# A two-layer decoder trunk: two more blocks a layer as seven products, with the sums, low parts and additions merged

## The chip, the cores and the metric

One core of a Trainium2 chip. The metric is the device time of one execution, in microseconds (us). TensorE multiplies matrices, VectorE and ScalarE work on elements, GpSimd (POOL) does small jobs and issues some DMAs, SyncE (SP) issues the weights' DMAs.

## The reference

Two layers, 256 tokens, width 2048, all float32. Each layer projects the tokens (`w_in`, 5632 columns), mixes them by heads, projects back (`w_out`), adds the residual and normalises; then the channel mixer:

```python
y = mixer_sublayer(x, w_in[l], lbs[l], a_norm_w[l], c_sinks[l], w_out[l], cos, sin)
x = layer_norm(ALPHA * x + y, ln1_g[l], ln1_b[l])
y = conv_ffn(x, w_gate[l], w_up[l], conv_w[l], conv_b[l], w_down[l])   # (silu(conv(x@w_gate)) * (x@w_up)) @ w_down
x = layer_norm(ALPHA * x + y, ln2_g[l], ln2_b[l])
```

The change touches the last product, `h @ w_down[l]`: h is 256 x 5632, `w_down[l]` is 5632 x 2048.

## The kernel before

**Splitting.** Each float32 operand is split into a high part in the fast format fp32r and a low part, the rest. A product of two operands is three TensorE products: high by high, high by low, low by high. The weights come in groups of 256 rows by 512 columns (512 KB) through a ring of six slots: SyncE loads `raw`, ScalarE copies it to `whi` (`split_hi`, L651), VectorE subtracts to `wlo`, which lies over `raw` (`split_lo`, L922). A slot is loaded anew once TensorE has used the group that was in it. In most of the kernel a group is twelve products of 512 columns (two row tiles, two tiles of tokens, three products): `rows_times_group`, L1394 to L1396.

**Down projection.** `w_down` has 22 pairs of row tiles and four column chunks of 512. The columns are taken in two halves of two chunks. Nine (pair, half) blocks of a layer are not done as two groups but as a *set* of seven products after Winograd: pairs 0 to 4 in the first half, 0 to 3 in the second. A set takes 7 x 3 = 21 products (L1558 to L1560) where two groups take 24. The rest are groups: 70 a layer (`DOWN`), of which the first 34 are the first half. `SETS_AT` says after which group TensorE does each set.

What a set needs:

- four weight blocks B11, B12, B21, B22 of 128 x 512 in `sraw`. SyncE issues the two loads (L480) in its own queue behind a later group's load, and waits there until the last set's products have read the slots. The differences T1 = B12 - B11, T3 = B22 - B12, T2 = B22 - T1, T4 = B21 - T2 are VectorE's (`set_sum`, L1051 to L1057, one instruction each);
- their seven high parts `shi` (ScalarE, `set_high`, L735, seven instructions) and low parts `slo` (VectorE, `set_low`, L1066, seven instructions). `slo` lies over `sraw`, so all sums come first;
- the matching forms S1 to S4 of the hidden tiles, made once a pair in the first half: `form_sums` (L1023 to L1032) and `form_low` (L1037, L1039) on VectorE, `form_high` on ScalarE.

**The order on the engines.** Each engine runs its program in order. VectorE's for the down projection is

```python
for n in range(DOWN):
    split_lo(layer, 0, BASE_DOWN + n)
    if n in (3, 5):
        up(layer, NC_FF - 1, (n - 3) // 2)
    if n in (5, 7):
        hidden_lo(layer, NC_FF - 1, (n - 5) // 2)
    set_steps(layer, n)
```

so step n begins with the low part of group n, and what `set_steps` puts into step n stands ahead of the low part of group n + 1. `hidden_lo` is L1208 (its high part on ScalarE, `hidden_hi`, L722, at steps 4 and 6). For a set after group a, step a - 1 has the forms' sums, step a T1, T3 and the forms' low parts, step a + 1 T2, T4 and the seven low parts. ScalarE's program has the same shape: `split_hi`, its own `set_steps`, `hidden_hi`, and in layer 1 from step 62 (`GB_AT`) one `gain_or_bias` (L708) a step: six rows of the last norm's gain and bias copied into PSUM banks, the first three into banks that the seven products used.

**After a half.** The results lie in eight PSUM banks. VectorE adds two banks by `y_chunk` (L984) at the third step after the last set, then the product banks to the residual `xres` in eleven additions (`add_products`, L1000 and L1003) over the next three steps, frees the banks and takes the statistics (L1014).

**The end of a layer.** The last five groups are done by `skewed_end`: first all five for the first 128 tokens (six products each), then for the others, so that the norm of the first can begin. For the first pass VectorE's low part of a group must be there every six products.

Of the kernel before, what the change touches and what calls it, by code (L numbers as in the profile page):

```python
# [25 lines left out]
ALPHA = (2 * DEPTH) ** 0.25  # L26
# [3 lines left out]
P = 128  # L30
# [12 lines left out]
SETS_AT = ((9, 14, 19, 24, 29), (42, 46, 50, 54))  # L43
# [7 lines left out]
SET_STEP = [a - 1 for a in SET_AFTER]  # L51
# [3 lines left out]
SUM_ORDER = ("T1", "T3", "T2", "T4")  # L55
LAST_READ = (4, 2)
SLOT = {"B11": 0, "B12": 1, "T3": 1, "B21": 2, "B22": 3, "T1": 4, "T2": 5, "T4": 6}
TARGET = (0, 2, 4, 7, 5, 6, 1)
SUMS = (((4,), (4, 6, 5)), ((4, 6, 7), (4, 6, 7, 5)))
# [9 lines left out]
LAYER_FILLS = GROUPS // RING  # L69
# [155 lines left out]
GB_AT = 62  # L225
# [5 lines left out]
def program(nc, x, x_t, w_in, lb_t, a_norm_w, c_sinks, w_out, ln1_g, ln1_b, w_gate, w_up, par_t,  # L231
# [4 lines left out]
    with ctx:  # L236
# [20 lines left out]
        forms = nc.alloc_sbuf_tensor_at("forms", [P, 3 * PREPARED + 1, 2, P], F32R, offset=mix_at)  # L257
# [24 lines left out]
        hT = nc.alloc_sbuf_tensor_at("hT", [P, FT, 2, SEQ], F32R, offset=arena_base)  # L282
        lnb1 = nc.alloc_sbuf_tensor_at("lnb1", [P, 2, D_MODEL], F32,
# [123 lines left out]
        def third_form(pair):  # L407

            if pair < len(SETS_AT[1]):
                return hT[:, GK * pair, :, P:SEQ]  # L410
            return forms[:, 3 * PREPARED + pair - len(SETS_AT[1]), :, :]

        def operand(pair, name):
# [3 lines left out]
            if name in ("S1", "S2", "S4"):  # L417
                return forms[:, 3 * pair + ("S1", "S2", "S4").index(name), :, :]
# [10 lines left out]
        def _(sp):  # L429
            def load(w, layer, moving, n, row, col):  # L430

                s = (moving + n) % RING
# [7 lines left out]
            for layer in range(DEPTH):  # L440
# [27 lines left out]
                for n in range(DOWN):  # L468
                    c, _, pair = down_group(n)
                    load(w_down, layer, 0, BASE_DOWN + n, pair * GK, c * CW)  # L470
                    if n - RING in SET_LOAD:
# [4 lines left out]
                        for kk in (1, 0):  # L476
# [3 lines left out]
                            sp.dma_start(sraw[:, 2 * kk:2 * kk + 2, :].rearrange("p s n -> p (s n)"),  # L480
# [157 lines left out]
        def _(act):  # L638
# [6 lines left out]
            def split_hi(layer, moving, n):  # L645

                s = (moving + n) % RING

                act.wait_ge(raw_in[s], layer * (LAYER_FILLS * 16) + ((moving + n) // RING + 1) * 16)
# [1151 lines left out]
```

## Time and profile before

| | us |
|---|---|
| runs | 2212.05, 2212.76, 2212.78 (median 2212.76) |
| profiled execution | 2212.4, its span 2210.4 |
| TensorE busy | 2196.4 |
| VectorE busy | 1527.7 |
| ScalarE busy | 1074.7 |
| GpSimd busy | 244.1 |

Times are from the start of the span. Busy is the time in which an engine had at least one instruction under way. TensorE's products overlap: one is shown as 0.39 us long, the next starts earlier. "Idle before" and a releaser say what ended an engine's idle time. The granted clock (PEclk) is TensorE's, 1.00 at full speed.

### The profile page before, as it was taken

Reading aid. Unit: us, or ns where it says so; the run is one execution under the profiler, and the core shown is the slowest. Engines: PE = TensorE matmul, PEld = TensorE weight load, DVE = VectorE, ACT = ScalarE, POOL = GpSimd, SP = SyncE. Lnnn points to the kernel's source line nnn. Section 1 sums busy time; section 2 is a strip of 40 time slices with the busy share of each in tenths; the row PEclk is TensorE's granted clock in tenths of the full one; section 3 lists DMA queues with packets and bytes.
Section 4 is the critical chain, followed back from the end, with each engine's and each line's share of the span. In section 5 each row is a group of like instructions: output and inputs, shape, how many; then the busy total and the mean of one; then the engine's idle time right before and its main releaser. Section 6 shows DMA issues by size and latency. Waiting matters only on the chain.

```text
span 2210.4 us, 28611 instructions
## 1 busy us (share of the span) xinstructions
PE 2196.4 (99%) x11370; PEld 1882.4 (85%) x11370; DVE 1527.7 (69%) x2034; ACT 1074.7 (49%) x1405; POOL 244.1 (11%) x250
## 2 busy tenths in 40 slices
PE   9999999999999999999999999999999999999998
PEld 7888888888888888888888888888888888888886
DVE  6655666776666666887785556767866676668877
ACT  5444555444444444544454454554444444445453
POOL 1751000130000000000008410002200000000001
PEclk9999999999999999999999999999999999999999
DMA  8655565666666666666665555656666666666665
GB/s 274 200 163 161 157 214 173 184 190 189 191 190 191 191 191 211 207 193 200 208 195 169 165 162 150 222 173 190 190 189 188 188 189 191 190 213 202 197 201 178
DMA packets 210213, 420.94 MB, mean 190 GB/s; under 512 B 13056, under 2 KB 15136, under 8 KB 209056
## 3 DMA queue, kind: packets, MB, share of 16 engines
q1 hardware_dynamic: 207216, 406.37, 59.0%
q0 software_dynamic: 2432, 12.22, 1.6%
q8 instruction: 90, 1.47, 0.3%
q10 hardware_dynamic: 432, 0.52, 0.1%
q14 instruction: 43, 0.35, 0.0%
HBM read 416.97 MB, written 2.10 MB: 190 GB/s over the span
## 4 chain that ended last, share of the span: by engine, by line
PE 98%; DVE 1%; DMA 0%; ACT 0%; issue 0%; POOLq 0%; POOL 0%; SPq 0%; DVEq 0%
PE ps L1508 29%; PE ps L1512 15%; PE ps L1396 15%; PE ps L1394 15%; PE ps L1395 15%; PE ps L1560 1%; PE ps L1559 1%; PE ps L1558 1%; PE ps L1439 1%; PE ps L1657 1%; PE ps L1631 1%; PE ps L1608 1%; DMA raw<-in_w_in_dram 0%; PE ps L1664 0%; PE ps L1382 0%; PE ps L1677 0%
## 5 line engine op out<-in xcount | busy, mean ns | idle before, releaser
L922 DVE TENSOR_TENSOR wlo<-raw,whi 128x1024 fp32r<-128x1024 f32 x731 | 921.8, 1272 | 500.8 <-ACT whi L651 495.2
L651 ACT ACTIVATE whi<-raw 128x1024 fp32r<-128x1024 f32 x731 | 767.0, 1058 | 714.7 <-DMA raw<-in_w_up_dram 218.5
L1508 PE MATMUL ps<-xT,whi 128*128 128x512 f32 x2816 | 657.3, 390 | 0.0
L1508 PEld LDWEIGHTS ps<-xT,whi 128*128 128x128 f32 x2816 | 522.4, 188 | 104.6 <-ACT qkT L672 0.4
L1394 PE MATMUL ps<-whi,xT 128*128 128x512 f32 x920 | 368.8, 401 | 0.0
L1396 PE MATMUL ps<-whi,xT 128*128 128x512 f32 x920 | 359.1, 390 | 0.0
L1395 PE MATMUL ps<-wlo,xT 128*128 128x512 f32 x920 | 358.2, 389 | 0.0
L1512 PEld LDWEIGHTS ps<-xT,wlo 128*128 128x128 f32 x2816 | 350.5, 192 | 7.5
L1512 PE MATMUL ps<-xT,wlo 128*128 128x256 f32 x2816 | 352.8, 283 | 0.0
L1394 PE MATMUL ps<-whi,hT 128*128 128x512 f32 x552 | 214.7, 389 | 0.0
L1395 PE MATMUL ps<-wlo,hT 128*128 128x512 f32 x552 | 214.7, 389 | 0.0
L1396 PE MATMUL ps<-whi,hT 128*128 128x512 f32 x552 | 214.7, 389 | 0.0
L1396 PEld LDWEIGHTS ps<-whi,xT 128*128 128x128 f32 x920 | 172.7, 188 | 37.1
L1395 PEld LDWEIGHTS ps<-wlo,xT 128*128 128x128 f32 x920 | 173.0, 188 | 34.1
L1394 PEld LDWEIGHTS ps<-whi,xT 128*128 128x128 f32 x920 | 172.9, 188 | 33.5 <-issue 0.2
L386 POOL TENSOR_TENSOR spare<-spare 128x1 f32<-128x1 f32 x6 | 3.0, 502 | 1198.7 <-PE ps L1560 1139.5
L1395 PEld LDWEIGHTS ps<-wlo,hT 128*128 128x128 f32 x552 | 103.6, 188 | 21.6
L1394 PEld LDWEIGHTS ps<-whi,hT 128*128 128x128 f32 x552 | 103.6, 188 | 21.5
L1396 PEld LDWEIGHTS ps<-whi,hT 128*128 128x128 f32 x552 | 103.6, 188 | 21.4
L735 ACT ACTIVATE shi<-sraw 128x512 fp32r<-128x512 f32 x126 | 74.9, 625 | 76.5 <-DMA sraw<-in_w_down_dram 58.3
L520 POOL TENSOR_TENSOR xres<-xres,lnb 128x512 f32<-128x512 f32 x32 | 52.3, 1633 | 323.7 <-PE ps L1512 270.1
L1066 DVE TENSOR_TENSOR slo<-sraw,shi 128x512 fp32r<-128x512 f32 x126 | 77.4, 685 | 0.6
(237 smaller groups left out, 1586.5 us busy)
## 6 DMA issues: line engine op xcount, KB each, us to landing
raw<-in_w_gate_dram SPq DMA_DIRECT2D x176, 512.0 KB, 4.0
raw<-in_w_up_dram SPq DMA_DIRECT2D x176, 512.0 KB, 4.0
raw<-in_w_in_dram SPq DMA_DIRECT2D x175, 512.0 KB, 3.7
raw<-in_w_down_dram SPq DMA_DIRECT2D x140, 512.0 KB, 3.7
raw<-in_w_out_dram SPq DMA_DIRECT2D x64, 512.0 KB, 3.8
sraw<-in_w_down_dram SPq DMA_DIRECT2D x36, 512.0 KB, 5.6
xres<-in_x_dram POOLq DMA_DIRECT2D x4, 512.0 KB, 6.0
lnb<-in_ln_g_dram POOLq DMA_DIRECT2D x2, 1024.0 KB, 7.6
```

The lines of the kernel that those rows point to most:

```text
L520: ins = pool.tensor_tensor(xres[:, t, cols], xres[:, t, cols], lnb1[:, a, cols], (ALU.mult, ALU.add)[a])
L651: act.activation(whi[:, s, :, :], raw[:, s, :, :], ACT.Copy).then_inc(hi_done, 1)
L735: act.activation(shi[:, SLOT[name], :], sraw[:, SLOT[name], :], ACT.Copy).then_inc(set_hi, 1)
L922: dve.tensor_tensor(wlo[:, s, :, :], raw[:, s, :, :], whi[:, s, :, :].bitcast(F32), ALU.subtract)\
L1066: dve.tensor_tensor(slo[:, SLOT[name], :], sraw[:, SLOT[name], :], shi[:, SLOT[name], :].bitcast(F32), ALU.subtract).then_inc(set_lo, 1)
L1394: pe.matmul(ps[:, bank, :], hi, whi[:, s, kk, :], start=start and kk == 0, stop=False)
L1395: pe.matmul(ps[:, bank, :], hi, wlo[:, s, kk, :], start=False, stop=False)
L1396: ins = pe.matmul(ps[:, bank, :], lo, whi[:, s, kk, :], start=False, stop=stop and kk == GK - 1)
L1439: ins = pe.matmul(ps[:, in_banks(0)[t], :], xT[:, GK * j + kk, part, t * P:(t + 1) * P], w[:, j % RING, kk, :], start=False, stop=j == GC ...
L1508: return pe.matmul(ps[:, bank, :], whi[:, s, kk, m * P:(m + 1) * P], xT[:, kt, :, :].rearrange("p a s -> p (a s)"), start=kt == 0, stop=kt ...
L1512: return pe.matmul(ps[:, bank, 0:SEQ], wlo[:, s, kk, m * P:(m + 1) * P], xT[:, kt, 0, :], start=False, stop=False, skip_group_check=True)
L1558: pe.matmul(ps[:, bank, :], hi, shi[:, s, :], start=fresh, stop=False)
```

## The change

One more pair is done as a set in each half: six in the first, five in the second, 11 sets a layer in place of 9, and 66 groups a layer in place of 70. In the first half the sets stand four groups apart, as in the second.

- `SETS_AT` gives the new places; `SUM_STEP` and `FORM_STEP` take the place of `SET_STEP`. For set 0 the sums are at steps 6 and 7, for the others at a and a + 1 as before; the forms' steps are a - 1 and a.
- The slots of `sraw` are put in another order, so that T1 and T3 are one instruction (two slots each) and the seven high and low parts are three instructions each, over runs of 2, 3 and 2 slots (`RUNS`): B21 and B22; T1, B11 and T3; T2 and T4. T2 and T4 stay two instructions.
- The eleven additions after a half become six, some over both tiles of tokens with one bank read twice, some over two chunks. `y_chunk` of a half keeps its step, the third after the last set.
- `gain_or_bias` is called twice a step at steps 62, 63 and 64.
- 362 groups a layer are no multiple of six, so slot and fill count are worked out from the group's number over both layers (`ring_slot`, `ring_fill`), and every use takes them.
- The sixth pair's forms have no room in `forms` and lie behind the hidden tiles (`forms_end`).

```diff
-SETS_AT = ((9, 14, 19, 24, 29), (42, 46, 50, 54))
+SETS_AT = ((8, 12, 16, 20, 24, 28), (39, 43, 47, 51, 55))
...
-SET_STEP = [a - 1 for a in SET_AFTER]
+FORM_STEP = [a - 1 for a in SET_AFTER]
+SUM_STEP = [6] + SET_AFTER[1:]
 PRODUCTS = ("A12", "S4", "A11", "S3", "S1", "S2", "A22")
 FACTORS = ("B21", "B22", "B11", "T3", "T1", "T2", "T4")
 PER_SET = len(FACTORS)
-SUM_ORDER = ("T1", "T3", "T2", "T4")
+SLOT = {"T1": 0, "B11": 1, "B12": 2, "T3": 2, "B21": 3, "B22": 4, "T2": 5, "T4": 6}
+RUNS = ((3, 5), (0, 3), (5, 7))
+RUN_OF = [next(r for r, (lo, hi) in enumerate(RUNS) if lo <= SLOT[name] < hi) for name in FACTORS]
...
-LAYER_FILLS = GROUPS // RING
+def ring_slot(layer, n):
+    return (layer * GROUPS + n) % RING
+def ring_fill(layer, n):
+    return (layer * GROUPS + n) // RING + 1
...
-GB_AT = 62
+GB_AT, GB_STEP = 62, 2
...
+        def three_forms(pair):
+            if 3 * pair + 3 <= KT:
+                return forms[:, 3 * pair:3 * pair + 3, :, :]
+            return forms_end[:, :, :, :]
...
-                            sp.dma_start(sraw[:, 2 * kk:2 * kk + 2, :].rearrange("p s n -> p (s n)"),
+                            sp.dma_start(sraw[:, 2 * kk + 1:2 * kk + 3, :].rearrange("p s n -> p (s n)"),
...
-            def set_high(layer, k, part):
-                for i in ((0, 1), (2, 3, 4), (5, 6))[part]:
-                    name = FACTORS[i]
-                    if i == 0:
-                        act.wait_ge(set_in[1], 16 * set_count(layer, k))
-                    if i == 2:
-                        act.wait_ge(set_in[0], 16 * set_count(layer, k))
-                    if name in SUM_ORDER:
-                        act.wait_ge(set_sums, 4 * (set_count(layer, k) - 1) + SUM_ORDER.index(name) + 1)
-                    act.activation(shi[:, SLOT[name], :], sraw[:, SLOT[name], :], ACT.Copy).then_inc(set_hi, 1)
+            def set_high(layer, k, run):
+                count = set_count(layer, k)
+                if run == 0:
+                    act.wait_ge(set_in[1], 16 * count)
+                elif run == 1:
+                    act.wait_ge(set_in[0], 16 * count)
+                    act.wait_ge(set_sums, 3 * count - 2)
+                else:
+                    act.wait_ge(set_sums, 3 * count)
+                slots = slice(*RUNS[run])
+                act.activation(shi[:, slots, :], sraw[:, slots, :], ACT.Copy).then_inc(set_hi, 1)
             def form_high(layer, pair):
                 act.wait_ge(hform_done, 3 * pair_count(layer, pair))
-                act.activation(forms[:, 3 * pair:3 * pair + 3, 0, :], hform[:, 0:3, :], ACT.Copy)
+                act.activation(three_forms(pair)[:, :, 0, :], hform[:, 0:3, :], ACT.Copy)
                 act.activation(third_form(pair)[:, 0, :], hform[:, 3, :], ACT.Copy).then_inc(hform_hi, 1)
             def set_steps(layer, n):
-                for k, at in enumerate(SET_STEP):
-                    if k < PREPARED and n == at + 1:
+                for k in range(len(SETS)):
+                    if k < PREPARED and n == FORM_STEP[k] + 1:
                         form_high(layer, k)
-                    if n == at + 1:
+                    if n == SUM_STEP[k]:
                         set_high(layer, k, 0)
-                    if n == at + 2:
+                    if n == SUM_STEP[k] + 1:
                         set_high(layer, k, 1)
                         set_high(layer, k, 2)
...
-                    if layer == DEPTH - 1 and 0 <= n - GB_AT < 2 * POOL_PIECE:
-                        gain_or_bias(layer, n - GB_AT)
+                    if layer == DEPTH - 1 and 0 <= n - GB_AT < 2 * POOL_PIECE // GB_STEP:
+                        for k in range(GB_STEP):
+                            gain_or_bias(layer, GB_STEP * (n - GB_AT) + k)
...
-            def add_products(layer, c, t):
-                cols = slice(c * CW, (c + 1) * CW)
-                if c % 2 == 0:
-                    wait_read(dve, layer, in_banks(c)[t], ("down", c))
-                for i, bank in enumerate(SUMS[t][c % 2]):
-                    if i == 0 and c % 2 == 1:
-                        link(dve.scalar_tensor_tensor(xres[:, t, cols], xres[:, t, cols], ALPHA, ps[:, bank, :],
-                                                      ALU.mult, ALU.add))
-                    else:
-                        link(dve.tensor_tensor(xres[:, t, cols], xres[:, t, cols], ps[:, bank, :], ALU.add))
+            def add_products(layer, half, part):
+                a, both = slice(2 * half * CW, (2 * half + 1) * CW), slice(2 * half * CW, (2 * half + 2) * CW)
+                b = slice((2 * half + 1) * CW, (2 * half + 2) * CW)
+                tokens = lambda bank: ps[:, bank, :].unsqueeze(1).broadcast_to([P, TT, CW])
+                second = xres[:, 1, both].rearrange("p (c s) -> p c s", c=2)
+                if part == 0:
+                    for t in range(TT):
+                        wait_read(dve, layer, in_banks(2 * half)[t], ("down", 2 * half))
+                    dve.scalar_tensor_tensor(xres[:, :, b], xres[:, :, b], ALPHA, tokens(4), ALU.mult, ALU.add)
+                    link(dve.tensor_tensor(xres[:, :, a], xres[:, :, a], tokens(4), ALU.add))
+                if part == 1:
+                    link(dve.tensor_tensor(second, second, tokens(6), ALU.add))
+                    link(dve.tensor_tensor(second, second, tokens(7), ALU.add))
+                if part == 2:
+                    link(dve.tensor_tensor(xres[:, 0, b], xres[:, 0, b], ps[:, 6, :], ALU.add))
+                    link(dve.tensor_tensor(xres[:, :, b], xres[:, :, b], tokens(5), ALU.add))
...
             def set_sum(layer, k, part):
-                done = 4 * (set_count(layer, k) - 1)
+                count = set_count(layer, k)
                 slot = lambda name: sraw[:, SLOT[name], :]
                 if part == 0:
                     for kk in range(GK):
-                        dve.wait_ge(set_in[kk], 16 * set_count(layer, k))
-                    if layer + k > 0:
-                        dve.wait_ge(set_used, PER_SET * (set_count(layer, k) - 1))
-                    dve.tensor_tensor(slot("T1"), slot("B12"), slot("B11"), ALU.subtract).then_inc(set_sums, 1)
-                    dve.wait_ge(set_sums, done + 1)
-                    dve.tensor_tensor(slot("T3"), slot("B22"), slot("B12"), ALU.subtract).then_inc(set_sums, 1)
+                        dve.wait_ge(set_in[kk], 16 * count)
+                    if count > 1:
+                        dve.wait_ge(set_used, PER_SET * (count - 1))
+                    dve.tensor_tensor(sraw[:, 0:3:2, :], sraw[:, 2:5:2, :], sraw[:, 1:3, :], ALU.subtract)\
+                        .then_inc(set_sums, 1)
                 else:
+                    dve.wait_ge(set_sums, 3 * count - 2)
                     dve.tensor_tensor(slot("T2"), slot("B22"), slot("T1"), ALU.subtract).then_inc(set_sums, 1)
-                    dve.wait_ge(set_sums, done + 3)
+                    dve.wait_ge(set_sums, 3 * count - 1)
                     dve.tensor_tensor(slot("T4"), slot("B21"), slot("T2"), ALU.subtract).then_inc(set_sums, 1)
-            def set_low(layer, k, part):
-                for i in ((0, 1), (2, 3, 4, 5, 6))[part]:
-                    name = FACTORS[i]
-                    if i == 0:
-                        dve.wait_ge(set_sums, 4 * set_count(layer, k))
-                    dve.wait_ge(set_hi, PER_SET * (set_count(layer, k) - 1) + i + 1)
-                    dve.tensor_tensor(slo[:, SLOT[name], :], sraw[:, SLOT[name], :],
-                                      shi[:, SLOT[name], :].bitcast(F32), ALU.subtract).then_inc(set_lo, 1)
+            def set_low(layer, k):
+                count = set_count(layer, k)
+                dve.wait_ge(set_sums, 3 * count)
+                for run in range(len(RUNS)):
+                    slots = slice(*RUNS[run])
+                    dve.wait_ge(set_hi, len(RUNS) * (count - 1) + run + 1)
+                    dve.tensor_tensor(slo[:, slots, :], sraw[:, slots, :], shi[:, slots, :].bitcast(F32),
+                                      ALU.subtract).then_inc(set_lo, 1)
             def set_steps(layer, n):
                 for half in range(2):
-                    summed, c = SETS_AT[half][-1] + 3, 2 * half
+                    summed = SETS_AT[half][-1] + 3
+                    if n == summed:
+                        y_chunk(layer, 1, 2 * half, in_banks(2 * half))
                     if n == summed + 1:
-                        for t in range(TT):
-                            add_products(layer, c, t)
+                        add_products(layer, half, 0)
                     if n == summed + 2:
-                        chunk_stats(c)
-                        add_products(layer, c + 1, 0)
+                        add_products(layer, half, 1)
+                        chunk_stats(2 * half)
                     if n == summed + 3:
-                        add_products(layer, c + 1, 1)
+                        add_products(layer, half, 2)
                         free_products()
                 if n == DOWN_ENDS[1] + LAG:
                     y_chunk(layer, 1, 1, in_banks(1))
-                for k, at in enumerate(SET_STEP):
-                    if k < PREPARED and n == at:
+                for k in range(len(SETS)):
+                    if n == SUM_STEP[k]:
+                        set_sum(layer, k, 0)
+                    if k < PREPARED and n == FORM_STEP[k]:
                         form_sums(layer, k)
-                    if n == at + 1:
-                        set_sum(layer, k, 0)
-                    if k < PREPARED and n == at + 1:
+                    if k < PREPARED and n == FORM_STEP[k] + 1:
                         form_low(layer, k)
-                    if n == at + 2:
+                    if n == SUM_STEP[k] + 1:
                         set_sum(layer, k, 1)
-                        set_low(layer, k, 0)
-                        set_low(layer, k, 1)
-                for half in range(2):
-                    if n == SETS_AT[half][-1] + 3:
-                        y_chunk(layer, 1, 2 * half, in_banks(2 * half))
+                        set_low(layer, k)
...
-                    pe.wait_ge(set_lo, PER_SET * (set_count(layer, k) - 1) + i + 1)
+                    pe.wait_ge(set_lo, len(RUNS) * (set_count(layer, k) - 1) + RUN_OF[i] + 1)
```

## Rows read from the trace of the kernel before

**Rows 1.** The page, chain that ended last, share of the span by engine

```profile
PE 98%; DVE 1%; DMA 0%; ACT 0%; issue 0%; POOLq 0%; POOL 0%; SPq 0%; DVEq 0%
```

**Rows 2.** Waits of TensorE: waited for, us in total, times, longest us

```profile
PE ps L1382 <- DVE xres L1155: 2.1, 6, 0.5
PE ps L1439 <- ACT whi L651: 0.7, 1, 0.7
```

**Rows 3.** Layer 0's down projection: window, length, busy (x instructions), PEclk, DMA share, GB/s

```profile
870.00:1085.00 215.00, 215.00 (x951) 178.01 (x950) 172.70 (x238) 106.36 (x140) 1.32 (x3) 1.00 0.65 209
```

**Rows 4.** TensorE in time, first product of five sets: start us, us

```profile
895.72 0.39 PE L1558 MATMUL ps<-shi,hT 128*128 128x512 f32 x1
...
914.08 0.39 PE L1558 MATMUL ps<-shi,hT 128*128 128x512 f32 x1
...
1024.92 0.39 PE L1558 MATMUL ps<-shi,hT 128*128 128x512 f32 x1
...
1995.08 0.39 PE L1558 MATMUL ps<-shi,hT 128*128 128x512 f32 x1
...
2155.55 0.39 PE L1558 MATMUL ps<-shi,hT 128*128 128x512 f32 x1
```

**Rows 5.** VectorE in time around layer 0's set 0 [idle before, releaser]

```profile
880.43 1.23 DVE L922 TENSOR_TENSOR wlo<-raw,whi 128x1024 fp32r<-128x1024 f32 x1 [1.04 <-ACT whi L651]
...
883.04 0.69 DVE L1208 TENSOR_TENSOR hT<-mix,hT 128x512 fp32r<-128x512 f32 x1
883.64 1.22 DVE L922 TENSOR_TENSOR wlo<-raw,whi 128x1024 fp32r<-128x1024 f32 x1
884.78 0.68 DVE L1023 TENSOR_TENSOR hsum<-hT 128x512 f32<-128x512 f32 x1
...
886.43 1.22 DVE L922 TENSOR_TENSOR wlo<-raw,whi 128x1024 fp32r<-128x1024 f32 x1
...
888.90 0.55 DVE L1037 TENSOR_TENSOR forms<-hform,forms 128x384 fp32r<-128x384 f32 x1
...
889.57 1.22 DVE L922 TENSOR_TENSOR wlo<-raw,whi 128x1024 fp32r<-128x1024 f32 x1
890.70 0.69 DVE L1055 TENSOR_TENSOR sraw<-sraw 128x512 f32<-128x512 f32 x1
...
892.15 4.30 DVE L1066 TENSOR_TENSOR slo<-sraw,shi 128x512 fp32r<-128x512 f32 x7
896.37 3.49 DVE L922 TENSOR_TENSOR wlo<-raw,whi 128x1024 fp32r<-128x1024 f32 x3
```

**Rows 6.** ScalarE in time, same place

```profile
879.33 1.06 ACT L651 ACTIVATE whi<-raw 128x1024 fp32r<-128x1024 f32 x1 [2.64 <-DMA raw<-in_w_down_dram]
880.30 0.62 ACT L722 ACTIVATE hT<-mix 128x512 fp32r<-128x512 f32 x1
```

**Rows 7.** Issues from 868.5 to 870.5: count, KB each, us to landing

```profile
sraw<-in_w_down_dram SPq DMA_DIRECT2D x2, 512.0 KB, 8.0
```

**Rows 8.** VectorE in time, layer 1: low part of group 6

```profile
1980.13 1.23 DVE L922 TENSOR_TENSOR wlo<-raw,whi 128x1024 fp32r<-128x1024 f32 x1 [0.98 <-ACT whi L651]
```

**Rows 9.** VectorE in time, second half of layer 0: T1 of a set

```profile
1033.47 0.69 DVE L1051 TENSOR_TENSOR sraw<-sraw 128x512 f32<-128x512 f32 x1 [4.12 <-DMA sraw<-in_w_down_dram]
```

**Rows 10.** VectorE, then ScalarE in time behind layer 1's last set

```profile
2160.59 1.28 DVE L984 SCALAR_TENSOR_TENSOR xres<-xres,ps 128x512 f32<-128x512 f32 x2 [1.65 <-PE ps L1560]
...
2172.28 2.13 DVE L1003 TENSOR_TENSOR xres<-xres,ps 128x512 f32<-128x512 f32 x3
...
2171.43 1.06 ACT L651 ACTIVATE whi<-raw 128x1024 fp32r<-128x1024 f32 x1 [10.88 <-DMA raw<-in_w_down_dram]
...
2174.58 0.60 ACT L708 ACTIVATE ps<-mix 128x512 f32<-128x512 f32 x1 [0.69 <-DVEq L1008]
2175.12 1.05 ACT L651 ACTIVATE whi<-raw 128x1024 fp32r<-128x1024 f32 x1
```

**Rows 11.** TensorE in time at the kernel's start

```profile
6.05 1.05 PE L1420 MATMUL ps<-whi,xT 128*128 128x512 f32 x2
```

More of the change, by code:

```diff
@@ L256, in program @@
         mix = sb("mix", [P, KT, SEQ])
[L257 removed]
+        forms = nc.alloc_sbuf_tensor_at("forms", [P, KT, 2, P], F32R, offset=mix_at)
         flat = mix[:, :, :].rearrange("p k s -> p (k s)")
@@ L410, in third_form @@
                 return hT[:, GK * pair, :, P:SEQ]
-            return forms[:, 3 * PREPARED + pair - len(SETS_AT[1]), :, :]
+            return forms[:, KT - 1, :, :]
+        def three_forms(pair):
+            if 3 * pair + 3 <= KT:
+                return forms[:, 3 * pair:3 * pair + 3, :, :]
+            return forms_end[:, :, :, :]
         def operand(pair, name):
@@ L417, in operand @@
             if name in ("S1", "S2", "S4"):
-                return forms[:, 3 * pair + ("S1", "S2", "S4").index(name), :, :]
+                return three_forms(pair)[:, ("S1", "S2", "S4").index(name), :, :]
             t, kk = int(name[1]) - 1, int(name[2]) - 1
@@ L430, in load @@
             def load(w, layer, moving, n, row, col):
-                s = (moving + n) % RING
+                s = ring_slot(layer, moving + n)
                 wait_groups(sp, layer, moving + n + 1 - RING)
@@ L918, in split_lo @@
             def split_lo(layer, moving, n):
-                s = (moving + n) % RING
+                s = ring_slot(layer, moving + n)
                 dve.wait_ge(hi_done, layer * GROUPS + moving + (n + 1))
@@ L1036, in form_low @@
                 dve.wait_ge(hform_hi, pair_count(layer, pair))
-                dve.tensor_tensor(forms[:, 3 * pair:3 * pair + 3, 1, :], hform[:, 0:3, :],
-                                  forms[:, 3 * pair:3 * pair + 3, 0, :].bitcast(F32), ALU.subtract)
+                dve.tensor_tensor(three_forms(pair)[:, :, 1, :], hform[:, 0:3, :],
+                                  three_forms(pair)[:, :, 0, :].bitcast(F32), ALU.subtract)
                 dve.tensor_tensor(third_form(pair)[:, 1, :], hform[:, 3, :], third_form(pair)[:, 0, :].bitcast(F32),
@@ L1442, in by_readiness, with half_group @@
                 ins.then_inc(pe_used, 1)
-            def half_group(n, stationary, pair, bank, c0, start, stop):
-                s, toks = n % RING, slice(P, 2 * P)
+            def half_group(layer, n, stationary, pair, bank, c0, start, stop):
+                s, toks = ring_slot(layer, n), slice(P, 2 * P)
                 for kk in range(GK):
@@ L1460, in halved_end @@
                 for i, pair in enumerate(pairs):
-                    ins = half_group(n0 + i, stationary, pair, bank, 0, False, i == HALVED - 1)
+                    ins = half_group(layer, n0 + i, stationary, pair, bank, 0, False, i == HALVED - 1)
                 ins.then_inc(half_tile, 1)
@@ L1467, in halved_end @@
                 for i, pair in enumerate(pairs):
-                    half_group(n0 + i, stationary, pair, late, HW, i == 0, i == HALVED - 1).then_inc(pe_used, 1)
+                    half_group(layer, n0 + i, stationary, pair, late, HW, i == 0, i == HALVED - 1).then_inc(pe_used, 1)
             def skewed_end(layer, which, n0, stationary, pairs, banks):
@@ L1536, in ffn_chunk @@
                                     wait_read(pe, layer, bank, ("xturn", 1))
-                                ins = (long_product if part is whi else short_product)(n % RING, kk, kt, m, bank)
+                                ins = (long_product if part is whi else short_product)(ring_slot(layer, n), kk, kt, m, bank)
                             if part is order[1]:
```

17 lines of the change are left out of this document (8 added, 9 removed).

## The prediction

> **What bounds the kernel now.** I read the page's chain of waits first: 98% of what ended last is TensorE [rows 1]. Then TensorE's own waits: after the start of the kernel it waits some 3 us in all, none of it in a down projection [rows 2]. Then the two stretches that the change touches: over 215 us of layer 0's down projection TensorE is busy for all 215.00, VectorE for 172.7 and ScalarE for 106.4 [rows 3]. So time falls only where TensorE gets fewer products, and rises wherever it is made to wait. What VectorE and ScalarE save is worth nothing as long as they keep ahead; the whole question is whether they still do, at every group.
>
> **Groups and sets in time.** Set 0 and set 1 of layer 0 begin at 895.72 and 914.08 [rows 4]. Between them lie one set (21 products) and five groups (60), so a product takes 18.36/81 = 0.2267 us, a group of twelve 2.72 and a set 4.76.
>
> **What is removed.** A pair in the seven-product form replaces two groups (24 products) by 21. Two more pairs a layer, two layers: 4 x 3 x 0.2267 = 2.72 us less on TensorE, all of it on the path. This is the whole gain, 0.12% of the time.
>
> **The two new sets at a spacing of four groups.** The period becomes 4 x 2.72 + 4.76 = 15.64 us, against 18.36 in the first half before. The second half has that period already: there the difference T1 starts 8.55 us after the last set's start (1033.47 against 1024.92) after 4.12 us of waiting for its weights [rows 4, 9], and TensorE never waits. In the first half the same sequence carries the forms' low parts too, 0.67 us (888.90 to 889.57), one low part of a group 1.13, T2 and T4 1.45 (890.70 to 892.15) and then the seven low parts [rows 5]. Those take 4.22 us, 0.60 each (892.15 to 896.37); a group's low part, twice as wide, takes 1.14 (883.64 to 884.78), so a column costs 1.04 ns and an instruction 0.07: in three instructions (2, 3 and 2 slots) they take 1.14 + 1.67 + 1.14 = 3.94. T1 and T3 in one instruction take 1.2. So from a set's start: T1/T3 8.55, forms 9.75, a group 10.4, T2/T4 11.55, first low run done at 14.1, second 15.8, third 16.9. The next set starts at 15.64, reads the second run 1.36 later and the third 3.40 later. Leads of 1.5, 1.2 and 2.1 us: no wait. The forms' sums (1.65 us) lie in the 4 us that VectorE waits for weights now, and ScalarE's copies, 3 instead of 7, have more room. I cost all this at nothing; if the leads are gone, each of eight sets would pay the missing part.
>
> **The additions after a half.** The eleven additions of a half become six instructions. An addition costs 0.72 us in its chain (three last 2.13 us, the last of them 0.69) of which 0.53 are columns [rows 10], so five fewer save VectorE about 5 x 0.19 = 0.95. They were hidden and stay so: the second chunk's evacuation now comes one step after the last additions, as before, and the group behind it is ready some 0.6 us ahead. In layer 0's second half the first group of the skewed end after the additions is ready some 14.8 us after the last set (13.15 from the step on the gains below, 0.4 until the next instruction, 1.22) and needed at 5.5 groups, 14.96: 0.2 us of lead, which I take as enough. The ring index and the new tile behind the hidden one change no instruction's time.
>
> **Where it costs: set 0.** Its sums move to steps 6 and 7 of VectorE's program, and the seven low parts go with them. Step 8 begins with the low part of group 8's weights, so that is now queued behind all of them, and TensorE needs it at 895.72 - 2 x 2.72 = 890.28. The start is fixed: VectorE begins group 6's low part at 880.43, released by ScalarE at 879.33, which waited for that group's DMA [rows 5, 6]. Nothing ahead of that changes. The set's weights landed about 8 us after an issue at 869 [rows 7], so T1/T3 need not wait. Then:
> - low part of group 6, to 881.57; T1/T3 to 882.7;
> - group 7: ScalarE now puts the first copy of the set (0.95) before the hidden tile's (0.52), so group 7's copy starts at 881.8 and VectorE's part at 882.86, to 884.0;
> - hidden tile's low part 0.60 (883.04 to 883.64), to 884.6; the forms' sums 1.65 (884.78 to 886.43), to 886.25;
> - T2/T4 1.45, to 887.7; three low runs 3.94, to 891.64;
> - group 8's low part, 1.22, to 892.86, and 0.1 until TensorE starts.
>
> TensorE waits from 890.28 to 892.96: 2.68 us. In layer 1 group 6 starts 0.34 us later relative to its set 0 (1980.13 against 1995.08, where layer 0 has 880.43 against 895.72) [rows 4, 5, 8]: 3.02 us. After it VectorE is ahead again. Before, the same seven low parts stood at step 10, behind which group 11 was needed only after the whole of set 0.
>
> **Where it costs: the last gains and biases.** In layer 1 ScalarE copies six rows into PSUM from step 62 on. Before, that is eight groups from the end, one in each step; now four groups from the end and two a step, each pair in front of the next group's copy. The first waits for the banks of the products. I count from the end of the last set (2155.55 + 4.76 = 2160.31). Before, the last addition ended at 2172.28 + 2.13, 14.1 after it, and the first gain started 0.17 behind that [rows 10]; now 0.95 sooner, at 13.3. Until then ScalarE stands at step 62 (group 62's copy is out by 12.2 [rows 10]). Then two gains (1.06) and a copy (0.95): copies of groups 63, 64 and 65 start at 14.35, 16.37 and 18.37, their low parts are done 1.10 + 1.23 later, and 0.1 to start. TensorE is then in the skewed end, which takes only 1.36 us a group: it wants 63 at 16.3, 65 at 19.04, and gets 65 at 20.8: 1.76 us, and the tail moves with it.
>
> **Sum.** -2.72 + 2.68 + 3.02 + 1.76 = +4.74. The profiled execution took 2212.4 us (2.0 more than its span), so 2217.2. The median of the runs, 2212.76, is 0.4 above it. A measurement of this kernel can tell about 0.2% from no change, 4.4 us, or 2217.2: the forecast sits on that bound.
>
> **Rivals.**
> - *No wait anywhere (not slower).* The place is VectorE's queue between group 6 and group 8: if the work there took 8.6 us instead of the 11.3 that I add up, and the gains fitted between copies, only the products would count: 2212.4 - 2.7 = 2209.7. For it: TensorE never waited in these stretches [rows 2, 3]. Against: every term is a duration of rows 5, and the order is written out. 0.07.
> - *Only set 0 costs.* If the last groups are far enough ahead when the gains begin, 1.76 goes: 2215.4. For it: before, no gain disturbed anything. 0.15.
> - *The clock falls in the waits.* All three stretches have a granted clock of 1.00, but no wait after the start was over 0.7 us [rows 2, 3]; how TensorE comes out of 2.7 or 3.0 us no row shows. At the kernel's start two products last 1.05 us [rows 11] instead of 0.39 + 0.23, TensorE's 1.2 GHz level: each loses 0.2 us. Some ten products at it behind each of the two long waits, my estimate, are 4 us: 2221.2. The Trainium skill, "TensorE: Matmul & The Clock Gate" (Part 1), says that the array's default is the throttled level and that idleness puts it back there; no run here shows it. 0.10.
> - *More waits.* A lead of 0.2 to 0.6 us behind the additions fails, or the merged instructions are slower than the single ones they replace: their floor is the columns alone (3584 of a set at 1.04 ns, 3.73 us), their ceiling the 4.22 of seven. The ceiling adds 0.3 to each wait at set 0, a failed lead 0.5 in places: 2218 to 2220. 0.08.
>
> **How the numbers follow.** My forecast has 0.60, as 2216.2 to 2218.2. The range leaves out the rival without waits and the one of the clock (0.17): 2214.5 to 2220.5. Faster by over 0.2% (under 2208.3) would need more than all products saved: 0.02. Over 2217.2 lie half of my forecast, the clock and the further waits: 0.48. The rest, with "no wait" and "only set 0", is 0.50.
>
> **What would show it.** Right: a wait of TensorE at group 8 in each layer, released by VectorE's low part, with the set's low runs directly before; three short ones in the last groups of layer 1, behind gains in ScalarE's row; none between sets. Wrong: TensorE busy all through; group 8's low part ahead of the set's; matmuls at 0.43 us behind the wait; or T1 waiting past 9 us after a set.

## The result, and the profile after

The changed kernel takes 2214.80 us (median of 21 runs, 2214.22 to 2216.64), the kernel before 2212.26 (21 runs, 2211.54 to 2212.95): ratio 1.0013, 95% interval [1.0007, 1.0019]. That is 2.54 us or 0.13% slower, within the 0.2% that I had taken as the bound of what a measurement can tell. It lies inside the stated range of 2214.5 to 2220.5, but only 0.3 us above its lower end, and below the narrower 2216.2 to 2218.2 to which I had given 0.60. The profiled execution took 2215.34 us, with a span of 2213.3 us against 2210.4.

The waits of TensorE over the whole kernel after, in the order of rows 2 (engine, line, waited for: us in total, times, longest):

```profile
PE ps L1416 <- DVE wlo L941: 3.9, 4, 1.8
PE ps L1389 <- DVE prob L916: 2.3, 1, 2.3
PE ps L1404 <- DVE xres L1177: 1.8, 4, 0.5
PE ps L1461 <- ACT whi L668: 0.9, 1, 0.9
```

The first line is new: TensorE's group products wait for VectorE's low part of a group. The second is the wait of the very first product of the kernel; the kernel before has it too, with the same 2.3 us, though [rows 2] does not show it. The other two are the old ones of [rows 2]. Where the longest wait stands, TensorE in time in layer 0 (start us, length us, instruction, idle before and its releaser):

```profile
889.87 0.39 PE L1417 MATMUL ps<-wlo,hT 128*128 128x512 f32 x1
890.10 0.39 PE L1418 MATMUL ps<-whi,hT 128*128 128x512 f32 x1
892.25 0.50 PE L1416 MATMUL ps<-whi,hT 128*128 128x512 f32 x1 [1.77 <-DVE wlo L941]
892.59 0.40 PE L1417 MATMUL ps<-wlo,hT 128*128 128x512 f32 x1
```

Products start 0.23 us apart up to 890.10, then comes the first of group 8 at 892.25: 1.92 us lost against that spacing, and 0.11 more because the next follows after 0.34 us. Together that is 2.04 us (2.49 us for two products that else take 0.45). VectorE in time over the same stretch, the after of [rows 5]:

```profile
879.77 1.23 DVE L941 TENSOR_TENSOR wlo<-raw,whi 128x1024 fp32r<-128x1024 f32 x1 [0.89 <-ACT whi L668]
880.91 1.22 DVE L1076 TENSOR_TENSOR sraw<-sraw 128x1024 f32<-128x1024 f32 x1
882.19 1.23 DVE L941 TENSOR_TENSOR wlo<-raw,whi 128x1024 fp32r<-128x1024 f32 x1
883.33 0.68 DVE L1230 TENSOR_TENSOR hT<-mix,hT 128x512 fp32r<-128x512 f32 x1
883.94 0.68 DVE L1048 TENSOR_TENSOR hsum<-hT 128x512 f32<-128x512 f32 x1
...
885.59 0.68 DVE L1080 TENSOR_TENSOR sraw<-sraw 128x512 f32<-128x512 f32 x1
886.31 0.69 DVE L1082 TENSOR_TENSOR sraw<-sraw 128x512 f32<-128x512 f32 x1
887.03 4.03 DVE L1091 TENSOR_TENSOR slo<-sraw,shi 128x1024 fp32r<-128x1024 f32 x3
890.98 1.22 DVE L941 TENSOR_TENSOR wlo<-raw,whi 128x1024 fp32r<-128x1024 f32 x1
```

From group 6's low part (879.77) to group 8's (890.98) lies an unbroken row of work: 11.21 us. In layer 1 the same row runs from 1979.59 to 1990.81 and TensorE loses 1.66 + 0.11 = 1.77 us at group 8:

```profile
1992.08 0.50 PE L1416 MATMUL ps<-whi,hT 128*128 128x512 f32 x1 [1.50 <-DVE wlo L941]
```

The end of layer 1, ScalarE in time, the after of [rows 10]:

```profile
2188.34 1.12 ACT L725 ACTIVATE ps<-mix 128x512 f32<-128x512 f32 x2 [1.85 <-DVEq L1033]
2189.40 1.05 ACT L668 ACTIVATE whi<-raw 128x1024 fp32r<-128x1024 f32 x1
2190.35 1.10 ACT L725 ACTIVATE ps<-mix 128x512 f32<-128x512 f32 x2
2191.39 1.04 ACT L668 ACTIVATE whi<-raw 128x1024 fp32r<-128x1024 f32 x1
2192.34 1.10 ACT L725 ACTIVATE ps<-mix 128x512 f32<-128x512 f32 x2
2193.38 1.04 ACT L668 ACTIVATE whi<-raw 128x1024 fp32r<-128x1024 f32 x1
```

Two gains stand ahead of each of the last three groups' copies, and TensorE waits at each of the three: 0.28, 0.50 and 0.50 us, with 0.11 behind each, 1.61 us in all. Two of TensorE's rows:

```profile
2193.75 0.50 PE L1416 MATMUL ps<-whi,hT 128*128 128x512 f32 x1 [0.33 <-DVE wlo L941]
...
2195.74 0.50 PE L1416 MATMUL ps<-whi,hT 128*128 128x512 f32 x1 [0.33 <-DVE wlo L941]
```

The trace's account is then 2.04 (group 8, layer 0) + 1.77 (group 8, layer 1) + 1.61 (the end) - 2.72 (products saved) = +2.70 us, for a span that grew by 2.9.

### The profile page after: what moved, and what is told of

It is laid out like the page before. It is cut to its first block, busy times and chain, and to the rows that moved or that the text cites. A ratio compares the mean times of both kernels' runs of the same rounds, so it can differ in the third digit from the quotient of the medians.

```text
span 2213.3 us, 28467 instructions
## 1 busy us (share of the span) xinstructions
PE 2195.0 (99%) x11358; PEld 1879.7 (85%) x11358; DVE 1532.4 (69%) x1954; ACT 1069.6 (48%) x1341; POOL 246.0 (11%) x250
## 4 chain that ended last, share of the span: by engine, by line
PE 96%; DVE 2%; DMA 1%; ACT 1%; issue 0%; POOLq 0%; POOL 0%; SPq 0%; DVEq 0%; ACTq 0%
PE ps L1530 29%; PE ps L1534 15%; PE ps L1416 14%; PE ps L1418 14%; PE ps L1417 14%; PE ps L1580 2%; PE ps L1581 2%; PE ps L1582 2%; PE ps L1461 1%; PE ps L1679 1%; PE ps L1653 1%; PE ps L1630 1%; DMA raw<-in_w_in_dram 0%; DVE wlo L941 0%; DVE slo L1091 0%; PE ps L1686 0%
## 5 line engine op out<-in xcount | busy, mean ns | idle before, releaser
L941 DVE TENSOR_TENSOR wlo<-raw,whi 128x1024 fp32r<-128x1024 f32 x723 | 909.1, 1268 | 491.2 <-ACT whi L668 487.1
L668 ACT ACTIVATE whi<-raw 128x1024 fp32r<-128x1024 f32 x723 | 756.2, 1058 | 639.5 <-DMA raw<-in_w_gate_dram 208.3
L1416 PE MATMUL ps<-whi,hT 128*128 128x512 f32 x520 | 202.9, 390 | 4.0 <-DVE wlo L941 3.9
L1418 PE MATMUL ps<-whi,hT 128*128 128x512 f32 x520 | 202.4, 389 | 0.0
L1417 PE MATMUL ps<-wlo,hT 128*128 128x512 f32 x520 | 202.3, 389 | 0.0
L753 ACT ACTIVATE shi<-sraw 128x1024 fp32r<-128x1024 f32 (+1 forms) x66 | 79.5, 1205 | 117.4 <-DMA sraw<-in_w_down_dram 72.8
L1416 PEld LDWEIGHTS ps<-whi,hT 128*128 128x128 f32 x520 | 97.6, 188 | 26.3 <-DVE wlo L941 6.2
L1418 PEld LDWEIGHTS ps<-whi,hT 128*128 128x128 f32 x520 | 97.6, 188 | 20.5
L1417 PEld LDWEIGHTS ps<-wlo,hT 128*128 128x128 f32 x520 | 97.6, 188 | 20.0
L1091 DVE TENSOR_TENSOR slo<-sraw,shi 128x1024 fp32r<-128x1024 f32 (+1 forms) x66 | 88.7, 1398 | 0.8
```

Source lines behind the costliest of these rows:

```text
L668: act.activation(whi[:, s, :, :], raw[:, s, :, :], ACT.Copy).then_inc(hi_done, 1)
L753: act.activation(shi[:, slots, :], sraw[:, slots, :], ACT.Copy).then_inc(set_hi, 1)
L941: dve.tensor_tensor(wlo[:, s, :, :], raw[:, s, :, :], whi[:, s, :, :].bitcast(F32), ALU.subtract)\
L1091: dve.tensor_tensor(slo[:, slots, :], sraw[:, slots, :], shi[:, slots, :].bitcast(F32), ALU.subtract).then_inc(set_lo, 1)
L1416: pe.matmul(ps[:, bank, :], hi, whi[:, s, kk, :], start=start and kk == 0, stop=False)
L1417: pe.matmul(ps[:, bank, :], hi, wlo[:, s, kk, :], start=False, stop=False)
```

## The experiments

All start from the changed kernel. Ratios are to runs of the kernel before on the same chip, with 95% intervals.

**Set 0 one step later** (e1_set0_step7):

```diff
-SUM_STEP = [6] + SET_AFTER[1:]
+SUM_STEP = [7] + SET_AFTER[1:]
```

> The changed kernel with set 0's sums and low parts one step later (steps 7 and 8; the low part of group 8 then stands in front of them). Theory (VectorE's queue at group 8 costs, and the gains cost by themselves): both waits at group 8 go, 2.04 and 1.77 us in the changed kernel's trace, so 2214.8 - 3.8 = 2211.0 (ratio to the kernel before 0.9994); set 0 itself is not late, its last low run ends about when the set begins and is read 3.4 us later; the three short waits in the last groups of layer 1 stay, 1.6 us. Rival (spacing of four groups or late weight loads make the wait): a wait of about 2 us stays at group 8 or moves to set 0 or group 9, and the time stays at 2214 to 2215.

Measured 2211.22 us, ratio 0.9995 [0.9986, 1.0003]: no clear difference from the kernel before. The time is 1.2 us below the kernel before where the changed one is 2.5 above it. Of TensorE's waits in the down projections only the three of layer 1's end are left. The forecast was 2211.0.

**The gains behind the last copy** (e2_gains_last):

```diff
-GB_AT, GB_STEP = 62, 2
+GB_AT, GB_STEP = 65, 6
```

> The changed kernel with all six gain and bias rows copied at step 65, behind ScalarE's copy of the last group, in place of two a step at 62, 63 and 64. Theory: the three short waits of layer 1's end go (1.6 us), the waits at group 8 stay: 2213.2. The six copies, 3.2 us, end before the first tile is normalised. Rival (the last groups are late because of VectorE's additions or of the DMAs of gain and bias, as layer 1 alone writes them for the output): the short waits stay and the time is 2214.8 or, if the norm now has to wait for the copies, above it.

Measured 2213.32 us (median of 11), ratio 1.0009 [1.0000, 1.0018]. In the trace stand the waits at group 8 (2.19 and 1.67 us), and none stands at the end. The forecast was 2213.2, but the median hides a spread that I had not expected. Three of the eleven runs took 2217.05 to 2217.80 us, at a mean granted clock of 0.997; the other eight took 2212.67 to 2214.21, median 2212.80, at 0.998 or 0.999. The three were not traced. The traced run e10_wait_3us below has the same 0.997, from two stretches at the 1.2 GHz level behind its waits, so the clock probably fell in these three as well.

**Both** (e3_both):

> Both edits together. Theory: only the saving of twelve products is left, 2212.3 - 2.7 = 2209.5 (ratio 0.9988), with no wait of TensorE in either down projection: both costs are independent and add up. Rival (one wait hides behind the other, or a set at a spacing of four is late in the first half): 2211 to 2213, with waits at other places.

Measured 2209.71 us, ratio 0.9987 [0.9978, 0.9996]. The waits of TensorE in this kernel are those of the kernel before, the first product's among them:

```profile
PE ps L1389 <- DVE prob L916: 2.3, 1, 2.3
PE ps L1404 <- DVE xres L1177: 1.9, 5, 0.5
PE ps L1461 <- ACT whi L668: 0.7, 1, 0.7
```

and VectorE around set 0 reads:

```profile
879.76 1.23 DVE L941 TENSOR_TENSOR wlo<-raw,whi 128x1024 fp32r<-128x1024 f32 x1 [0.69 <-ACT whi L668]
881.23 1.23 DVE L941 TENSOR_TENSOR wlo<-raw,whi 128x1024 fp32r<-128x1024 f32 x1 [0.24 <-ACT whi L668]
...
885.77 1.22 DVE L941 TENSOR_TENSOR wlo<-raw,whi 128x1024 fp32r<-128x1024 f32 x1
...
889.03 4.03 DVE L1091 TENSOR_TENSOR slo<-sraw,shi 128x1024 fp32r<-128x1024 f32 x3
```

Group 8's low part now starts at 885.77, 4.4 us before TensorE wants the group, and the set's low parts end at 893.06, with the set's first product at 892.93, which needs only the first run. The two costs are independent and add up (by the medians 3.6 us less than the changed kernel in e1, 1.5 less in e2, 5.1 less with both); what is left is the saving of the products, 2212.40 - 2209.71 = 2.69 against 2.72 forecast. This version is 0.12% faster than the kernel before and faster than the changed one.

**The merging without the new sets** (e4_merged_only):

```diff
-SETS_AT = ((8, 12, 16, 20, 24, 28), (39, 43, 47, 51, 55))
+SETS_AT = ((9, 14, 19, 24, 29), (42, 46, 50, 54))
-SUM_STEP = [6] + SET_AFTER[1:]
+SUM_STEP = SET_AFTER[:]
-GB_AT, GB_STEP = 62, 2
+GB_AT, GB_STEP = 62, 1
```

> The merged sums, high parts, low parts and additions and the ring index alone, with the nine sets a layer of the kernel before at their old places and steps, and one gain row a step from 62. Theory (TensorE sets the time and never waited): no difference, 2212.3, ratio 1.000 within 0.0003, though VectorE is busy about 5 us less. Rival (VectorE's or ScalarE's time matters by itself): 1 us or more faster.

Measured 2212.40 us, as the kernel before on that chip: ratio 1.0000 [0.9991, 1.0009]. VectorE's busy time fell from 1527.7 to 1511.5 us, by 16 and not by the 5 expected, and bought nothing here.

**Low parts one by one in the faster version** (e5_single_lows, from e3_both):

```diff
-                    slots = slice(*RUNS[run])
...
-                    dve.tensor_tensor(slo[:, slots, :], sraw[:, slots, :], shi[:, slots, :].bitcast(F32),
-                                      ALU.subtract).then_inc(set_lo, 1)
+                    for q in range(*RUNS[run]):
+                        ins = dve.tensor_tensor(slo[:, q, :], sraw[:, q, :], shi[:, q, :].bitcast(F32), ALU.subtract)
+                    ins.then_inc(set_lo, 1)
```

> The faster version (set 0 at steps 7 and 8, gains at step 65; 2209.71) with the seven low parts as seven instructions again, ScalarE's copies still merged. Seven take about 0.28 us more than three. In the first half the first low run leads its set by at least 0.9 us and the last product run by more. Theory: no difference, 2209.7, no wait. Rival (the merging is what makes the spacing of four groups possible in the first half): waits at sets 1 to 5, 0.1 to 0.3 us each, 1 to 3 us in all.

Measured 2209.94 us, ratio 0.9988 [0.9980, 0.9997], no wait. Merging the low parts is not needed.

**Additions one by one in the faster version** (e6_single_adds, from e3_both; here the part with the two banks of the second tile):

```diff
-                    link(dve.tensor_tensor(second, second, tokens(6), ALU.add))
-                    link(dve.tensor_tensor(second, second, tokens(7), ALU.add))
+                    for bank in (6, 7):
+                        for cols in (a, b):
+                            add(1, cols, bank)
...
+                def add(t, cols, bank):
+                    link(dve.tensor_tensor(xres[:, t, cols], xres[:, t, cols], ps[:, bank, :], ALU.add))
```

> The faster version with the eleven additions of a half one by one, each waited for, in the same steps. In the changed kernel's trace the merging took 1.06 us off the way from the half's first addition to the next group (13.19 against 14.25 us), and the smallest leads behind it are 0.66 us at group 36 and 0.27 us at group 62, in both layers. Theory: the leads are used up, TensorE waits about 0.45 us at group 36 and 0.84 us at group 62 in each layer, with 0.1 for each restart 3.0 us in all: 2212.7. So of the merging only the additions' part earns something, and only at the two new spacings. Rival (VectorE catches up in time, it has 31% of the time free): 2209.7, no wait.

Measured 2213.13 us, ratio 1.0004 [0.9995, 1.0013]: 3.4 us more than the faster version, 3.0 forecast. The waits stand at the two groups named, at 995.55 (0.78 us, 0.3 over the forecast) and 1089.70 (0.85) in layer 0, and 0.46 and 0.84 in layer 1:

```profile
995.55 0.50 PE L1423 MATMUL ps<-whi,hT 128*128 128x512 f32 x1 [0.61 <-DVE wlo L941]
```

```profile
1089.70 0.50 PE L1423 MATMUL ps<-whi,hT 128*128 128x512 f32 x1 [0.69 <-DVE wlo L941]
```

So the merged additions are what these new places of the sets stand on: worth nothing in the nine-set kernel (e4_merged_only), 3.4 us in this one.

**Set 0's work early in the nine-set kernel** (e7_early_set0_nine: as e4_merged_only, but with the changed kernel's line `SUM_STEP = [6] + SET_AFTER[1:]`):

> The merged instructions with the nine sets at their old places (2212.40), with one change: set 0's sums and low parts at steps 6 and 7 in place of 9 and 10, though the set is done after group 9. No product is added or removed. Theory: VectorE's queue between the starts of group 6's and group 8's low parts is 11.21 us in the changed kernel; the forms' sums (1.65) now come a step later, so it is 9.56, and TensorE waits at group 8 for 9.56 + 1.22 + 0.05 after group 6's start, which the DMA sets. In the run of the merged kernel group 6 started at 881.4 and 1981.0, in the kernel before at 880.4 and 1980.1, with group 8 due at 890.3 and 1989.6: waits of 1 to 2 us in each layer, 2214.5 to 2216. Rival (the waits come from the closer sets or from set 0 being one group earlier): 2212.4.

Measured 2215.64 us, ratio 1.0015 [1.0007, 1.0024]: 3.2 us lost with no product added or moved. VectorE in time, layer 0:

```profile
880.88 1.23 DVE L941 TENSOR_TENSOR wlo<-raw,whi 128x1024 fp32r<-128x1024 f32 x1 [1.38 <-ACT whi L668]
...
886.49 4.03 DVE L1091 TENSOR_TENSOR slo<-sraw,shi 128x1024 fp32r<-128x1024 f32 x3
890.44 1.22 DVE L941 TENSOR_TENSOR wlo<-raw,whi 128x1024 fp32r<-128x1024 f32 x1
```

The row from group 6 to group 8 is 890.44 - 880.88 = 9.56 us, the figure forecast, and TensorE's group 8 starts at 891.71, 1.40 late; in layer 1 1.71.

**Set 0 at its natural step** (e8_set0_step8, with the gains at step 65):

```diff
-SUM_STEP = [6] + SET_AFTER[1:]
+SUM_STEP = SET_AFTER[:]
```

> The version with the gains at step 65 and set 0's sums and low parts at steps 8 and 9, one later still than in the faster version, that is where every other set has them. Theory: the low parts of groups 8 and 9 stand before set 0's, group 6's start of about 879.5 puts the last low run's end near 893.7, just behind the set's start at 893.1, and it is read 3.4 us later: no wait, 2209.7 as at steps 7 and 8. So only the step that stands in front of group 8's low part costs. Rival (set 0 needs an early start because its load is late, which is why it was moved): a wait of 1 us or more at set 0 in each layer, 2211 or more.

Measured 2209.45 us, ratio 0.9987 [0.9978, 0.9996], no wait. The early start of set 0 served nothing: steps 7 and 8 both do, and only step 6 costs.

**Longer waits, for the clock** (e9_longer_wait, with the gains at step 65; the extra sums write the values that `hsum` gets anyway):

```diff
+                for _ in range((4, 10)[layer] if pair == 0 else 0):
+                    link(dve.tensor_tensor(hsum[:, :, :], hT[:, k0:k0 + GK, 0, :].bitcast(F32),
+                                           hT[:, k0:k0 + GK, 1, :].bitcast(F32), ALU.add))
```

> The changed kernel with the gains at step 65 and, ahead of the forms' sums of pair 0, the first of these sums repeated 4 times in layer 0 and 10 times in layer 1 (the same values again, 0.72 us each). They lie between group 6 and group 8 on VectorE, so TensorE's wait at group 8 becomes about 2 + 2.9 = 4.9 us in layer 0 and 1.8 + 7.2 = 9 us in layer 1. This measures whether the clock falls in such a wait, the rival of the prediction. If it stays at 2.4 GHz the products behind the wait stand 0.227 us apart and the time is 2213.3 + 10.1 = 2223.4; if it falls to 1.2 GHz they stand 0.427 us apart for some us and the time is 2 to 6 us more.

Measured 2227.79 us in one run, 4.4 over the 2223.4 that an unchanged clock would give. TensorE in time in layer 0:

```profile
889.77 0.39 PE L1421 MATMUL ps<-whi,hT 128*128 128x512 f32 x1
894.43 0.79 PE L1419 MATMUL ps<-whi,hT 128*128 128x512 f32 x1 [4.27 <-DVE wlo L941]
895.02 0.63 PE L1420 MATMUL ps<-wlo,hT 128*128 128x512 f32 x1
895.45 0.63 PE L1421 MATMUL ps<-whi,hT 128*128 128x512 f32 x1
```

and the two windows behind it (length, busy of PE, PEld, DVE, ACT, POOL, granted clock, DMA share, GB/s):

```profile
895.00:900.00 5.00, 5.00 (x14) 3.90 (x13) 4.93 (x9) 0.61 (x1) 0.00 (x0) 0.57 0.00 0
900.00:905.00 5.00, 5.00 (x23) 4.12 (x22) 1.25 (x2) 0.72 (x2) 0.00 (x0) 1.00 0.73 196
```

Products 0.43 us apart and a granted clock of 0.57 over the window: the 1.2 GHz level, up to 899.3. The waits were 4.43 and 9.16 us, and the slow products behind them cost 2.4 and 2.3 us more (the 0.11 behind any wait included).

**Waits of about 3 us** (e10_wait_3us: the same edit with 1 and 2 repetitions):

> As the kernel with the longer waits, with 1 repeated sum in layer 0 and 2 in layer 1. The waits at group 8 become about 2.7 and 3.3 us, the size that the prediction had forecast. In the runs so far the clock stayed at 2.4 GHz behind waits of 1.4 to 2.2 us and fell to 1.2 GHz behind 4.4 and 9.2 us, which cost 2.3 us each on top of the wait. If it stays here, the time is 2213.3 + 2.2 = 2215.5; for each of the two in which it falls, 2.3 more. My theory cannot say which.

Measured 2219.06 us in one run. The waits were 2.78 and 3.16 us, and the clock fell behind both; in layer 1:

```profile
1992.47 0.39 PE L1421 MATMUL ps<-whi,hT 128*128 128x512 f32 x1
1995.86 0.58 PE L1419 MATMUL ps<-whi,hT 128*128 128x512 f32 x1 [3.01 <-DVE wlo L941]
1996.24 0.63 PE L1420 MATMUL ps<-wlo,hT 128*128 128x512 f32 x1
1996.67 0.63 PE L1421 MATMUL ps<-whi,hT 128*128 128x512 f32 x1
```

and a window behind it, as above:

```profile
1996.00:2000.00 4.00, 4.00 (x11) 3.15 (x12) 4.00 (x6) 1.05 (x2) 0.00 (x0) 0.57 0.00 2
```

It cost 1.7 us on top of each wait, not 2.3. In layer 0 the products behind the wait began at full speed, and the slow spacing came only 0.84 us after the first of them:

```profile
892.87 0.50 PE L1419 MATMUL ps<-whi,hT 128*128 128x512 f32 x1 [2.62 <-DVE wlo L941]
893.21 0.40 PE L1420 MATMUL ps<-wlo,hT 128*128 128x512 f32 x1
893.45 0.46 PE L1421 MATMUL ps<-whi,hT 128*128 128x512 f32 x1
893.71 0.63 PE L1419 MATMUL ps<-whi,hT 128*128 128x512 f32 x1
894.14 0.63 PE L1420 MATMUL ps<-wlo,hT 128*128 128x512 f32 x1
```

**Other rows in the first groups of the nine-set kernel** (e11_nine_other_rows, from e4_merged_only):

```diff
-    return c, n - first, n - first + len(SETS_AT[c // 2])
+    pairs = list(range(len(SETS_AT[c // 2]), GD))
+    if c == 0:
+        pairs = pairs[1:] + pairs[:1]
+    return c, n - first, pairs[n - first]
```

> The kernel of merged instructions with nine sets (2212.40), with the groups of the first column chunk in another order: pairs 6 to 21 and then 5, so that groups 0 to 6 load the same rows of the down weights as the kernels with eleven sets do. Nothing else changes and the time stays at 2212.4. What is read is VectorE's start on group 6, counted from the down projection's first product: 11.9 to 12.6 us in the six layers of the three profiled kernels with nine sets, 10.5 to 11.7 in the eighteen of the nine with eleven sets. If the rows that are loaded set it (the DMAs around the first set's load), it falls to 11.7 or less in both layers; if it stays above 11.9, something else in those kernels does.

One run, 2212.65 us, beside 2212.64 of the kernel before. The down projection's first product and VectorE's start on group 6, layer 0:

```profile
868.69 0.39 PE L1419 MATMUL ps<-whi,hT 128*128 128x512 f32 x1
...
880.37 1.23 DVE L944 TENSOR_TENSOR wlo<-raw,whi 128x1024 fp32r<-128x1024 f32 x1 [0.66 <-ACT whi L671]
```

That is 11.68 us, and 10.84 in layer 1. Both fell below 11.7, the first only just. So it points to the rows that the DMAs read, on one profile. It does not prove them: this run was on another chip than e4_merged_only and e7_early_set0_nine, no nine-set kernel with the old order was profiled on that chip, and the eleven-set kernel that was (e8_set0_step8) starts at 10.79 and 10.70, near the low end of its kind. Why the loads land sooner stays open.

## Why the prediction was right

The mechanism, the places and the direction were right. One length in it was wrong, and with it the size of the loss: 2.5 us between the medians where the sum gave 4.7.

- **The saving**, 12 products, 2.72 us: e3_both gives 2.69 of it once the waits are gone.
- **Four groups between sets cost nothing.** T1/T3 of set 1 came 8.65 us after set 0's start (8.55 forecast), the last low part ended at 17.07 (16.9), and no set of eleven waited in either layer. In e5_single_lows there is room even for single low parts.
- **The additions.** The lead (the time from the end of a group's low part to the product that reads it) at group 36 was 0.66 us (0.6 forecast), at group 62 0.27 (0.2), the same in both layers, and they hold. The prediction said only that they stay hidden; e6_single_adds shows that without the merging they do not.
- **The queue at group 8.** The place, the releaser and the length were right: from group 6's low part to group 8's I had added up 891.64 - 880.43 = 11.21 us, and the trace has 11.21 (11.22 in layer 1). e1_set0_step7, e7_early_set0_nine and e8_set0_step8 move only this work, and the wait goes and comes with it.
- **The step that was off** is "The start is fixed ... Nothing ahead of that changes". Counted from the down projection's first product, group 6's low part began 11.91 and 12.26 us on in the kernel before, and 11.21 and 10.93 in the changed one, because its DMA landed sooner (7.2 us after issue against 7.9 in layer 0). So the waits were 1.92 and 1.66 us, with 0.11 each for a slow second product that I had left out, in place of 2.68 and 3.02: together 1.9 of the 2.0 us by which my sum (+4.74) exceeds the trace's account (+2.70). Over the nine profiled kernels with eleven sets the start lies at 10.5 to 11.7, over three with nine at 11.9 to 12.6, so it is more than scatter. But within one kind, too, the traces differ by up to about 1 us, and the wait moves with the start; I had treated it as one number. What had changed ahead of it was which rows the first groups load: with pair 5 now done as a set, groups 0 to 6 load pairs 6 to 12. e11_nine_other_rows supports that, with the reserve named there.
- **The gains** cost 1.61 us in the trace; 1.76 was forecast. Between the runs it is 1.62 us by the medians (2.54 above the kernel before for the changed kernel, 0.92 for e2_gains_last), and 2.14 if the three long runs of e2_gains_last are left out, so the trace is the better measure.
- **The rivals.** "No wait" and "only set 0" fall with the trace. "The clock falls in the waits" did not happen in the profiled execution, and all 21 runs of the changed kernel have a mean granted clock of 0.998 or 0.999. But at 0.10 it was weighed too low. In e10_wait_3us the clock fell behind 2.78 and 3.16 us, for 3.4 us in all (4 estimated), and my forecast waits were 2.68 and 3.02; three runs of e2_gains_last, which has the same queue at group 8, probably saw it too. Had the loads landed as before, it would by these figures have likely been 2217.2 + 3.4 = 2220.6, just outside the range. That the forecast held is in part luck: the waits came out shorter than forecast, and with waits this short the clock, whose fall the sum left out, stayed up.

## What to carry to other kernels

In a kernel with one full engine, a helper's instruction costs nothing until it stands in a queue ahead of something that the full engine needs soon: take the helper's row from the last point that a DMA fixes to the item that is needed next, add it up, and set it against the due time. Work that is moved earlier to be safe can itself make the wait, as set 0's did here. The point that a DMA fixes differed here by about 1 us between traces, so give the sum a range, and ask what a somewhat longer wait would do to TensorE's clock. Merging helpers' instructions is worth only the lead that it makes, so measure the leads, and judge the merging together with the change that uses them up.

## What the runs showed of the hardware

- A longer wait of TensorE can cost more than itself. Behind traced waits of 1.40, 1.66, 1.67, 1.71, 1.92 and 2.19 us, in three kernels, the products ran on at 2.4 GHz (0.23 us apart, but for the second, 0.34 behind the first). Behind 2.78, 3.16, 4.43 and 9.16 us, in two kernels with one run each, they came at 1.2 GHz (0.43 apart) for some us, which cost 1.7, 1.7, 2.4 and 2.3 us more. The Trainium skill, "TensorE: Matmul & The Clock Gate" (Part 1), says that idleness puts the array back to the throttled level; these four waits agree, and the six shorter ones show that a short one need not. Where between them it begins, and whether it is the same in every run, is not shown: the kernel with the waits of 2.19 and 1.67 us had three longer runs in eleven, about 4.4 us each.
- Which rows of a weight matrix the loads around it read seems to move a DMA's landing by about 1 us (e11_nine_other_rows, one profile, on another chip than those it is compared with).
- A tensor with one PSUM bank read twice through a broadcast costs what plain columns cost: 1.22 us for 1024 in the changed kernel (L1022, at 1079.07), as the low part of a group.
